# The value projection of a gated linear attention mixer, moved from a stage of its own into the two stages behind it

### Which function is being tuned?

```python
def _c_streams(h, w_in, gate_up, gate_b):
    q, k, v, g, low = _split(h @ w_in, C_WIDTHS)
    b, s = h.shape[:2]
    qkv = (_heads(q, H_C).astype(jnp.float32) * DK_C ** -0.5,
           _heads(k, H_C).astype(jnp.float32),
           _heads(v, H_C).astype(jnp.float32))
    low = low.reshape(b, s, 2, GATE_RANK)
    log_a = [_heads(jax.nn.log_sigmoid((low[:, :, d] @ gate_up[d] + gate_b[d]).astype(jnp.float32)) / GATE_TAU, H_C)
             for d in range(2)]
    return qkv, log_a, g
...
        cum = jnp.cumsum(la, axis=2)
        rel = cum[:, :, :, None, :] - cum[:, :, None, :, :]
        rel = jnp.where(causal[:, :, None], rel, -jnp.inf)
        scores = jnp.einsum('bhtk,bhsk,bhtsk->bhts', qc, kc, jnp.exp(rel))
        out = jnp.einsum('bhtk,bhkv->bhtv', qc * jnp.exp(cum), st) + jnp.einsum('bhts,bhsv->bhtv', scores, vc)
```

### What does the change do?

The stage of the values is gone. A new class `ValuesByHalves` loads and splits the same weights in two halves of 512 columns, and makes the values in 8 units (a tile of 128 tokens by 512 columns), each in 4 pieces of 6 matmuls of 128x512. The first 8 pieces stand in the decays stage, behind TensorE's gate matmuls, and the splits of the first half between the Abs and the bias additions there. The other 24 pieces stand behind the score matmuls of 16 of the 19 steps, one or two in each; the second half is split in steps 6 to 8. The loads of the first half begin with the decays stage, with two slots. The accumulator of the context scores is halved: each direction is multiplied in two halves, copied out by ScalarE for the first direction and added by VectorE for the second. The buffers of the decays and scores stages lie in tiles that are free then.

```diff
--- before.py
+++ after.py
@@ -401,6 +401,92 @@
                 for i in range(tiles):
                     for g, (a, b) in enumerate(groups):
                         nc.scalar.activation(dst[:, i, a:b], acc[:, i * len(groups) + g, 0:b - a], ACT.Copy)
+
+class ValuesByHalves:
+
+    WIDTH, UNITS, PIECES = 512, 8, 4
+    BESIDE_DECAYS = 8
+    BESIDE_SCORES = {1: 2, 2: 1, 3: 2, 4: 1, 5: 2, 8: 1, 9: 2, 10: 1, 11: 2, 12: 1, 13: 2, 14: 2, 15: 1, 16: 2, 17: 1, 18: 1}
+    SPLIT_HI, SPLIT_LO = {6: (0, 1), 7: (2, 3)}, {7: (0, 1), 8: (2, 3)}
+
+    def __init__(self, nc, st, name, weights, raw, xt, dst):
+        self.nc, self.weights, self.xt, self.dst = nc, weights, xt, dst
+        self.raw = raw.rearrange("p s (a c) -> p s a c", a=2)
+        self.hi, self.lo = st.sb(name + "_hi", [P, KD, self.WIDTH], F32R), st.sb(name + "_lo", [P, KD, self.WIDTH], F32R)
+        self.acc = st.ps(name + "_acc", [P, 2, 512])
+        self.s_loaded = [st.sem(f"{name}_loaded{j}") for j in range(2)]
+        self.s_hi, self.s_lo, self.s_free, self.s_unit, self.s_taken = (
+            st.sem(f"{name}_{k}") for k in ("hi", "lo", "free", "unit", "taken"))
+        self.piece, self.took = 0, 0
+
+    def load(self, sp, first, count):
+        for n in range(first, first + count):
+            if n >= 2:
+                sp.wait_ge(self.s_lo, 2 * (n - 1))
+            g, j = divmod(n, 4)
+            src = self.weights[2 * j:2 * j + 2, :, g * self.WIDTH:(g + 1) * self.WIDTH].rearrange("a p c -> p a c")
+            sp.dma_start(self.raw[:, n % 2], src).then_inc(self.s_loaded[n % 2], 16)
+
+    def split_hi(self, act, g, k):
+        if k % 2 == 0:
+            act.wait_ge(self.s_loaded[k // 2 % 2], 16 * (2 * g + k // 4 + 1))
+            if g:
+                act.wait_ge(*((self.s_free, k // 2 + 1) if k // 2 < 3 else (self.s_unit, 4)))
+        self.nc.scalar.activation(self.hi[:, k, :], self.raw[:, k // 2 % 2, k % 2, :], ACT.Copy).then_inc(self.s_hi, 1)
+
+    def split_lo(self, dve, g, k):
+        dve.wait_ge(self.s_hi, KD * g + k + 1)
+        self.nc.vector.tensor_tensor(self.lo[:, k, :], self.raw[:, k // 2 % 2, k % 2, :], self.hi[:, k, :].bitcast(F32),
+                                     ALU.subtract).then_inc(self.s_lo, 1)
+
+    def multiply(self, pe, count):
+        for _ in range(count):
+            unit, j = divmod(self.piece, self.PIECES)
+            g, i = divmod(unit, 4)
+            if j == 0 and unit >= 2:
+                pe.wait_ge(self.s_taken, unit - 1)
+            for k in (2 * j, 2 * j + 1):
+                if i == 0:
+                    pe.wait_ge(self.s_lo, KD * g + k + 1)
+                ins = products(self.nc, self.acc[:, unit % 2, :], part(self.xt, slice(None), k, slice(i * P, (i + 1) * P)),
+                               (self.hi[:, k, :], self.lo[:, k, :]), start=(k == 0), stop=(k == KD - 1))
+            if j == self.PIECES - 1:
+                ins.then_inc(self.s_unit, 1)
+            elif g == 0 and i == 3:
+                ins.then_inc(self.s_free, 1)
+            self.piece += 1
+
+    def take(self, act, through):
+        while self.took < through:
+            g, i = divmod(self.took, 4)
+            act.wait_ge(self.s_unit, self.took + 1)
+            self.nc.scalar.activation(self.dst[:, i, g * self.WIDTH:(g + 1) * self.WIDTH], self.acc[:, self.took % 2, :],
+                                      ACT.Copy).then_inc(self.s_taken, 1)
+            self.took += 1
+
+    def units_at(self, n):
+
+        return (self.BESIDE_DECAYS + sum(c for m, c in self.BESIDE_SCORES.items() if m <= n)) // self.PIECES
+
+    def sync(self, sp):
+        self.load(sp, 6, 2)
+
+    def tensor(self, pe, n):
+        self.multiply(pe, self.BESIDE_SCORES.get(n, 0))
+
+    def vector(self, dve, n):
+        for j in self.SPLIT_LO.get(n, ()):
+            self.split_lo(dve, 1, 2 * j)
+            self.split_lo(dve, 1, 2 * j + 1)
+
+    def scalar(self, act, n):
+        for j in self.SPLIT_HI.get(n, ()):
+            self.split_hi(act, 1, 2 * j)
+            self.split_hi(act, 1, 2 * j + 1)
+        self.take(act, self.units_at(n - 1))
 
 
 def modulate(nc, name, h, pair, x, mods, shift, cols, ahead=None):
@@ -975,7 +1061,7 @@
         project(nc, name + "_down", down_ahead, KF, hidden_pair, T, (), into=(x, gate), host=host, quota=down_quota, opening=opening)
 
 
-def decayed_scores(nc, name, q, k, directions, masks, at, off, ctx=None, scale=1.0):
+def decayed_scores(nc, name, q, k, directions, masks, at, off, ctx=None, scale=1.0, side=None, space=None):
 
 
 
@@ -985,17 +1071,21 @@
 
     with Stage(nc, name) as st:
         nd, last = len(directions), LEVELS + 1 + (ctx is not None)
-        qd, kd = st.sb("qd", [P, 2, H, T]), st.sb("kd", [P, 2, H, T])
-        near, far, exp_near, exp_far = (st.sb(n, [P, H, T]) for n in ("near", "far", "exp_near", "exp_far"))
+        if space:
+            qd, kd, near, far, exp_near, exp_far = space
+        else:
+            qd, kd = st.sb("qd", [P, 2, H, T]), st.sb("kd", [P, 2, H, T])
+            near, far, exp_near, exp_far = (st.sb(n, [P, H, T]) for n in ("near", "far", "exp_near", "exp_far"))
         zeros = st.sb("zeros", [P, 1])
         acc = st.ps("acc", [P, 2, H * NT, P])
-        ctx_acc = st.ps("ctx_acc", [P, 2, H, T]) if ctx else None
-        s_init, s_ready, s_scored, s_kept, s_exp, s_grown = (
-            st.sem(n) for n in ("init", "ready", "scored", "kept", "exp", "grown"))
+        ctx_acc = st.ps("ctx_acc", [P, H, T]) if ctx else None
+        s_init, s_ready, s_scored, s_kept, s_exp, s_grown, s_ctx, s_ctx_kept = (
+            st.sem(n) for n in ("init", "ready", "scored", "kept", "exp", "grown", "ctx", "ctx_kept"))
 
         plan = [(0, 0)] + [(d, level) for d in range(nd) for level in range(1, last + 1)]
         grown = lambda d, level: 2 * (d * last + level)
         kept = lambda n: sum(level <= LEVELS + 1 for _, level in plan[:n + 1])
+        scored = kept
 
         def halves(ap, size):
 
@@ -1006,6 +1096,11 @@
             return (0, 1) if directions[d][1] else (1, 0)
 
         with nc.Block() as block:
+            if side:
+                @block.sync
+                def _(sp):
+                    side.sync(sp)
+
             @block.vector
             def _(dve):
                 init = Steps(dve, s_init)
@@ -1022,7 +1117,7 @@
                     d, level = plan[n]
                     if level > LEVELS + 1:
                         return
-                    dve.wait_ge(s_scored, n + 1)
+                    dve.wait_ge(s_scored, scored(n))
                     if level == LEVELS + 1:
                         ins = nc.vector.tensor_copy(off[d], acc[:, n % 2, 0:H, :])
                     else:
@@ -1044,7 +1139,10 @@
                     b, size = n % 2, 2 ** (level - 1)
                     dve.wait_ge(s_exp, 2 * n)
                     if n >= 2:
-                        dve.wait_ge(s_scored, n - 1)
+                        if plan[n - 2][1] > LEVELS + 1:
+                            dve.wait_ge(s_ctx, 2)
+                        else:
+                            dve.wait_ge(s_scored, scored(n - 2))
                         dve.wait_ge(s_ready, 2 * n)
                     if level <= LEVELS + 1:
                         nc.vector.tensor_tensor(halves(qd[:, b], size)[:, :, tc], halves(q, size)[:, :, tc],
@@ -1077,7 +1175,14 @@
                                                 ALU.add).then_inc(s_grown, 1)
                         dve.wait_ge(s_grown, grown(d, level + 1))
                     keep(n - 1)
+                    if side:
+                        side.vector(dve, n)
                 keep(len(plan) - 1)
+                if ctx:
+                    dve.wait_ge(s_ctx_kept, 2)
+                    for i in range(2):
+                        dve.wait_ge(s_ctx, 3 + i)
+                        nc.vector.tensor_tensor(ctx[2][:, i], ctx[2][:, i], ctx_acc[:], ALU.add).then_inc(s_ctx_kept, 1)
 
             @block.scalar
             def _(act):
@@ -1095,10 +1200,14 @@
                         pairs = [(exp_near[:], near[:]), (exp_far[:], far[:])]
                     for out, src in pairs:
                         nc.scalar.activation(out, src, ACT.Exp, scale=scale).then_inc(s_exp, 1)
-                if ctx:
-                    act.wait_ge(s_scored, len(plan))
-                    for i in range(2):
-                        nc.scalar.activation(ctx[2][:, i], ctx_acc[:, i], ACT.Copy)
+                    if ctx and n == last + 1:
+                        for i in range(2):
+                            act.wait_ge(s_ctx, 1 + i)
+                            nc.scalar.activation(ctx[2][:, i], ctx_acc[:], ACT.Copy).then_inc(s_ctx_kept, 1)
+                    if side:
+                        side.scalar(act, n)
+                if side:
+                    side.scalar(act, len(plan))
 
             @block.tensor
             def _(pe):
@@ -1117,12 +1226,18 @@
                             tc, sc = sides(d)
```

(54 more changed lines are left out.)

### What did one profiled run look like?

How to read it: one execution, slowest core, us unless ns; L and a number is a source line. 1 busy time by engine, 2 the same in 40 slices (tenths; PEclk the granted TensorE clock), 3 DMA queues, 4 the chain that set the end, 5 groups by cost and what they waited for, 6 DMA issues and landing times. The chain is left out here.

```text
span 3927.5 us, 35711 instructions
## 1 busy us (share of the span) xinstructions
PE 2981.9 (76%) x11860; PEld 1785.7 (45%) x11860; DVE 2292.6 (58%) x4972; ACT 1011.0 (26%) x2409; POOL 965.1 (25%) x874
## 2 busy tenths in 40 slices
PE   6658978998977778887777777777695665777776
PEld 1648977946755633332322322222383652222223
DVE  4567857865264676447556755555426478555554
ACT  1335415414343411111111111111333231111112
POOL 0000000000000323344444444444000035444442
PEclk8879988999889889999999999999897878999999
DMA  8515735653101249999999999999320129999996
GB/s 323 179 41 185 241 112 177 228 205 103 35 1 65 75 176 408 422 422 421 422 421 421 421 422 421 422 421 421 145 86 1 65 75 376 421 422 421 422 421 264
DMA packets 171219, 1053.67 MB, mean 268 GB/s; under 512 B 18956, under 2 KB 22668, under 8 KB 64192
## 3 DMA queue, kind: packets, MB, share of 16 engines
q0 software_dynamic: 119808, 838.91, 52.0%
q1 hardware_dynamic: 51264, 213.00, 15.1%
HBM read 1050.79 MB, written 1.05 MB: 268 GB/s over the span
## 5 line engine op out<-in xcount | busy, mean ns | idle before, releaser
L2187 PE MATMUL peer_fetch_summed<-peer_fetch_raw,peer_fetch_diag 128*128 128x512 f32 x3072 | 1437.3, 613 | 503.7 <-ACT peer_fetch_diag L2126 503.7
L2082 DVE CUSTOM_DVE_ANT_0 peer_fetch_raw<-peer_fetch_raw,peer_rows 128x1024 f32<-128x1024 f32 x768 | 940.3, 1225 | 842.5 <-DMA peer_fetch_raw<-in_peer_uv,peer_fetch_experts 841.9
L2187 PEld LDWEIGHTS peer_fetch_summed<-peer_fetch_raw,peer_fetch_diag 128*128 128x128 f32 x3072 | 564.6, 193 | 1366.6 <-ACT peer_fetch_diag L2126 779.8
L1992 POOL DMA_INDIRECT peer_fetch_raw<-in_peer_uv,peer_fetch_experts x768 | 853.4, 1111 | 1184.8 <-PE peer_fetch_summed L2187 1060.2
L2117 ACT ACTIVATE peer_fetch_gelu<-peer_fetch_score 128x2 f32<-128x2 f32 x384 | 78.1, 203 | 1616.0 <-DVE peer_fetch_score L2082 1616.0
L2126 ACT ACTIVATE peer_fetch_diag<-all_constants,peer_fetch_gelu 128x128 f32<-128x128 f32 x768 | 260.1, 386 | 0.3
L1907 POOL TENSOR_TENSOR peer_keys_lo<-peer_pick_wq_raw,peer_keys_hi 128x256 fp32r<-128x256 f32 x8 | 5.6, 729 | 904.9 <-ACT peer_keys_hi L1871 904.9
L120 PE MATMUL ffn_up_acc<-first_h_hi,ffn_up_hi 128*128 128x256 f32 x704 | 199.6, 284 | 29.3 <-DVE ffn_up_lo L968 29.3
L120 PE MATMUL ffn_up_acc<-first_h_lo,ffn_up_hi 128*128 128x256 f32 x704 | 199.2, 283 | 0.0
L120 PE MATMUL ffn_up_acc<-first_h_hi,ffn_up_lo 128*128 128x256 f32 x704 | 199.2, 283 | 0.0
L120 PEld LDWEIGHTS ffn_up_acc<-first_h_hi,ffn_up_hi 128*128 128x128 f32 x704 | 134.5, 191 | 30.0 <-issue 30.0
(11 more groups left out here) (565 smaller groups left out, 4759.2 us busy)
## 6 DMA issues: line engine op xcount, KB each, us to landing
in_up_raw<-in_w_up SPq DMA_DIRECT2D x88, 512.0 KB, 4.4
mod_weights<-in_ada_w SPq DMA_DIRECT2D x24, 1024.0 KB, 7.7
first_h<-in_ada_w POOLq DMA_DIRECT2D x48, 512.0 KB, 5.4
peer_fetch_next_raw<-in_w_mod SPq DMA_DIRECT2D x24, 1024.0 KB, 8.9
ffn_down_raw<-in_w_down SPq DMA_DIRECT2D x32, 704.0 KB, 6.6
peer_pick_wq_raw<-in_peer_wq SPq DMA_DIRECT2D x32, 512.0 KB, 3.3
peer_fetch_raw<-in_peer_uv,peer_fetch_experts POOLq DMA_INDIRECT x768, 18.3
in_in_raw<-in_ab_w_in SPq DMA_DIRECT2D x17, 512.0 KB, 5.6
```

The source lines that it names most:

```text
L1992: nc.gpsimd.indirect_dma_start(raw[:, n % ring].rearrange("p c d -> p (c d)"), None, uv_rows, bass.IndirectOffsetOnAxis(index[:, i, e:e + ...
L2082: nc.vector.tensor_tensor_reduce(raw[:, n % ring, 0, :], raw[:, n % ring, 0, :], rows[:, i, :], 1.0, 0.0, ALU.mult, ALU.add, score[:, i, e ...
L2187: ins = nc.tensor.matmul(summed[:, i % 2, half, :], diag[:, n % dring, :], raw[:, n % ring, 1, half * 512:(half + 1) * 512], start=(e == 0 ...
```

### How fast was the old version?

| | us |
|---|---|
| time, median of 3 (3923.8 to 3929.8) | 3928.86 |
| the profiled execution, its span | 3927.5 |
| TensorE busy | 2981.9 (76%) |
| VectorE busy | 2292.6 (58%) |
| ScalarE busy | 1011.0 (26%) |
| mean granted TensorE clock | 0.927 |

### What did the forecast say?

TensorE was taken to bound the values stage, a chain through all engines the decays, VectorE the scores. Terms of -50.5, 6, 3, 5, 4 and 2.5 us gave -30 us, so 3899 us (3886 to 3916).

### Did it help?

New time over old: 0.9902, so faster.

The changed kernel takes 3890.48 us (median of 4, 3882.46 to 3894.67), the kernel before 3926.6 us in the same comparison (median of 4). The ratio is 0.9902 with a 95% interval of 0.989 to 0.9914, which is 34 to 43 us less. The profiled executions span 3892.5 and 3927.5 us, 35.0 us apart.

A forecast was written before the change was run, and what follows sets the result against it.

The forecast's parts named there:

- The removed stage, 50.5 us: Ahead of the decays: the whole values stage, from its first split to the decays' first matmul, goes, 50.5 us less.
- The time and the side: Whole kernel: 3899 us, range 3886 to 3916 us; chances faster 0.95, same 0.03, slower 0.02.
- The decays, put at 6 us more: Decays stage: 8 splits in the chain, 3 us, and 8 hosted pieces ending behind it at the lower clock; 6 us together.
- TensorE slightly overfull in the scores stage: Scores steps: with one or two pieces TensorE needs 4.1 us on average against 3.88 us a step; 3 us more.
- late copies and waits: Allowance added to the sum for late takes and waits, 2.5 us more.
- Eight subtractions of the values' weights on VectorE: Scores stage: eight half-width subtractions on VectorE, which bounds it, cost half of the former 9.5 us; 5 us more.
- The context scores multiplied in two halves: Scores stage: ScalarE's copies between and behind two 3.1 us halves hold up the next Exp; with last-step additions 4 us.
- The strongest way to the other side: Clock of 1.2 GHz throughout: scores 47 us longer, bound by TensorE, decays 10 us; about 3936 us; slower 0.02.

### Why was the prediction right, and which of its terms were not?

**The cause.** The kernel is 34 to 43 us faster because the values stage, 50.5 us in which TensorE worked 44.0 us, ScalarE 12.6 us and VectorE 9.5 us, is gone, and its 44 us of matmuls now run where TensorE was idle. In the profiled executions the stretch from the gate's last evacuation to the first matmul of the decays shrank from 50.85 to 0.31 us, the decays stayed at 33.6 us, the scores grew from 94.1 to 110.0 us, and the sum over the kernel is -35.0 us. With the values left out of the changed kernel altogether, decays and scores were only 11.6 us shorter. So 50.5 us were exchanged for 11.6 us of hosting and for 5.4 us by which the scores are longer even without values; the decays without values are 1.2 us shorter than before. The 5.4 us are the halved context accumulator: the kernel before with that part alone had a scores stage 5.2 us longer.

**The removed stage, 50.5 us: right.** It was read from the start of its first split to the first matmul of the next stage, and the changed kernel shows -50.5 us.

**The time and the side: right.** Forecast were 3899 us with 3886 to 3916 us; the median was 3890.5 us, 4.5 us above the lower bound. A gain of 30 us was forecast, and 35.0 us show in the profiled pair and 36.1 us in the medians; the other 2.3 us of the distance are that the forecast started from 3928.9 us, and the kernel before took 3926.6 us beside the changed one. The 5 us between 30 and 35 are the decays (6.1 us too many) less the scores (1.4 us too few), and small shares of the stages around.

**The decays, put at 6 us more for splits in the chain and for hosted matmuls that end behind it: wrong, they cost nothing (-0.1 us).** The hosted matmuls did not end behind the chain. They began 18.1 us into the stage, not 21 us, ran at the lower clock for the first ten or so (0.43 us from start to start) and then at full clock (0.23 us), and ended at 2925.6 us, 2 us ahead of the stage's end at 2927.7 us. The splits and the waits for the two slots cost 1.1 us net, by the run without values. What the step left out is what the removed stage did to TensorE's clock. Before, TensorE sat idle for 4.36 us while the values were copied out, and the 8 matmuls for the low rank took 9.50 us at a granted clock of 0.74; after the change they follow the gate's matmuls after 0.73 us and take 7.04 us at 1.00. With an idle stage put back ahead of them they took 8.90 us at 0.79, and the decays 2.1 us more. The Trainium skill, in "TensorE: Matmul & The Clock Gate", under "What's actually happening", says that the clock is gated by how busy the engine has lately been and has the two rates 1.2 and 2.4 GHz. The granted clocks and durations here agree with that. Of the 2.5 us that the matmuls for the low rank gained, 1.2 us reached the end of the stage in the run without values.

**TensorE slightly overfull in the scores stage, put at 3 us, with 2.5 us for late copies and waits: too high.** The work of 3.4 or 4.8 us in steps of 3.88 us adds up as forecast, and the clock did rise, from 0.77 to 0.88 as a mean. But a step's scores are needed only a step later, and steps 6 and 7 carry no pieces, so the lag hardly reached VectorE: steps 1 to 7, with 8 pieces, took 23.64 us against 23.44 us, and steps 12 to 18 26.64 us against 26.22 us. These are 0.6 us. A late copy of a finished unit of the values, between the Exp of steps 11 and 12, cost 1.5 us more, and went away with two thirds of the products. So of the 5.5 us, 2.1 us are left. With a third of the products in it the stage was only 1.2 us shorter.

**Eight subtractions of the values' weights on VectorE, put at 5 us: 3.9 us.** With the load wait taken away, steps 7 to 9 cost 2.3 us more than before and step 9 to 10 1.6 us.

**The context scores multiplied in two halves, put at 4 us: 2.5 us in the changed kernel (1.6 us between the Exp of steps 10 and 11, and 0.9 us at the end), 5.2 us by themselves.** The mechanism is the one forecast, ScalarE held between two copies with the next Exp behind. What wasn't forecast is that its price hangs on TensorE's clock: the second half of the first direction took 3.78 us at a granted clock of 0.50 with the values left out, and 1.99 us at 1.00 in the changed kernel. It isn't settled by the hosted matmuls alone: in the changed kernel with an idle stage ahead of the decays, whose scores code is the same, that half took 3.53 us, and the step 3.2 us more than before instead of 1.6 us. What decides it was not tested.

**Missing from the sum: the wait for a weight load, 7.4 us, nearly half of what the scores stage grew.** The forecast counted the two slots in the decays and not in the scores. There, the seventh load is issued only after VectorE's subtractions of step 7, takes 3.8 us, and ScalarE is idle for 9.05 us until it lands; the Exp of step 8 waits behind it, and VectorE is idle for 7.32 us. With slots of their own for the last two loads the stage fell from 110.0 to 102.6 us. So that the time fell into the range is in part luck, since errors of both signs met: 6 us too many in the decays, 3.4 us too many for TensorE and late copies, 1.1 and 1.5 us too many for subtractions and halves, 7.4 us too few here.

**The strongest way to the other side** needed TensorE at 1.2 GHz throughout. The granted clock was 0.85 and 0.88 as a mean in the two stages. In the scores it was 0.75 without the values, 0.81 with a third of their products and 0.88 with all: the hosted matmuls themselves kept it up.

**Open.** The seven traces reach the gate's last evacuation between 2883.3 and 2895.4 us. The kernel before and the one with only the halved accumulator have the same code up to there and are 12.1 us apart; the changed kernel and the four variants of it also have the same code up to there and are up to 7.9 us apart. The cause was not sought, and it is why differences of a few microseconds are read here from stages and not from totals. In the profiled pair that gives the -35.0 us the two are 1.0 us apart at this point.

### What carries over to other kernels?

A stage that is bound by one engine can be taken apart and placed behind that engine's own instructions in stages bound by others. What it cost there was little for its matmuls (two thirds of them gone from the scores stage gave 1.2 us) and more for what their feeding (splits, loads) puts on in-order engines in the chain. For each hosted instruction that waits for a transfer, follow the transfer back to what frees its slot: if that is an instruction of the same step, everything behind it in the queue waits for the whole load. When a stage is removed, price the next one anew, since TensorE may enter it at another clock.

### What did the runs show of the hardware?

- The price of matmuls depended on the granted clock. 8 fp32 matmuls of 128x512 took 7.04 us at 1.00 after 0.73 us of idle time, 8.90 us at 0.79 after 5.26 us and 9.50 us at 0.74 after 4.36 us; 4 fp32 matmuls of 128x256 took 3.78 us at 0.50 and 1.99 us at 1.00.
- The clock at which one group of matmuls ran was not the same in each execution of the same code: the second half of the context's first direction took 1.99 us in the changed kernel and 3.53 us in the variant whose only difference lies in a stage ahead of the decays. The halved accumulator cost 5.2 us alone and 2.5 us in the changed kernel.
- Two loads of 512 KB issued in the middle of the scores stage: the first landed 3.8 us after its issue, and with its slot freed only by an instruction of the same step the stage was 7.4 us longer than with a free slot.
